# Routing of the expert layer: one selection matrix for both parts of the rows, the low part on VectorE

### What does this kernel compute?

```python
def rmsnorm(x, g):
    xf = x.astype(jnp.float32)
    y = xf * lax.rsqrt(jnp.mean(xf * xf, axis=-1, keepdims=True) + EPS)
    return (y * g.astype(jnp.float32)).astype(x.dtype)

def swiglu(t, wg, wu, wd):
    return (jax.nn.silu(t @ wg) * (t @ wu)) @ wd

def moe_swiglu(h, router_w, wg, wu, wd):       # 8 experts, 2 per token, 1792 wide
    t = h.reshape(B * S, D)
    logits = (t @ router_w).astype(jnp.float32)
    top_v, top_i = lax.top_k(logits, TOP_K)
    top_w = jax.nn.softmax(top_v, axis=-1)
    gates = jnp.sum(jax.nn.one_hot(top_i, N_EXPERTS) * top_w[..., None], axis=1)
    out = jnp.zeros((B * S, D), jnp.float32)
    for e in range(N_EXPERTS):
        out = out + gates[:, e:e + 1] * swiglu(t, wg[e], wu[e], wd[e])
    return out

x = x + moe_swiglu(rmsnorm(x, norm_ffn[1]), ...)
return rmsnorm(x, norm_final)
```

### What was edited?

One float16 selection matrix, with 1/4 in place of 1, serves both parts of the rows; the normed rows of the expert layer are four times as large to make up for it. The low part of the rows is written by VectorE straight as float16, and the subtraction on GpSimd and the scaled copy on ScalarE are gone. Places count from 1, which drops one step. The top two are carried through to the picks block by block, ahead of the second block's scaling. The gap between the top two is taken on GpSimd; Tanh and a dummy Silu come before the gather on ScalarE. The high parts of chunks 1 and 2 are made earlier. The number of jobs is computed first; the gate columns and the list of further jobs move into the first job, behind chunk 3. TensorE has three stretches of dummy matmuls. The two loads of gains wait for a later event. Declarations of tiles and semaphores are left out below.

```diff
@@ -42,7 +42,7 @@
 CHUNK = 2048
 FW = 256
 MASKED = -1e30
-LIFT = 4096.0
+LIFT = 4.0
 
 
 def trunk(nc, x, positions, norm_mix, w_in, conv_w, conv_b, lru_wa, lru_ba, lru_wx, lru_bx,
...
@@ -576,6 +577,7 @@
             with sp.Fori(0, E) as i:
                 job(i, i)
             sp.wait_ge(jobs_ready, 1)
+            sp.wait_ge(job_list_ready, 1)
             last = sp.value_load(jobs[0:1, 0:1], min_val=E - 1, max_val=E - 1 + MORE)
             with sp.If(last > E - 1):
                 with sp.Fori(E, last + 1) as i:
@@ -607,11 +609,12 @@
             pool.iota(i8[:], pattern=[[1, E]], base=0, channel_multiplier=0,
                       allow_small_or_imprecise_dtypes=True).then_inc(constants_made, 1)
 
-            def rms(k):
+            def rms(k, lift=1.0):
 
                 for b in range(NB):
                     pool.wait_ge(squares_summed, NB * k + b + 1)
-                    step(pool.tensor_scalar(mean[:, b:b + 1], ssq[:, b:b + 1], 1.0 / D, EPS, ALU.mult, ALU.add))
+                    step(pool.tensor_scalar(mean[:, b:b + 1], ssq[:, b:b + 1], 1.0 / (D * lift ** 2), EPS / lift ** 2,
+                                            ALU.mult, ALU.add))
                     pool.tensor_tensor(rstd[:, b:b + 1], mean[:, b:b + 1], mhalf[:, 0:1], ALU.pow).then_inc(rstd_ready, 1)
 
...
@@ -649,7 +652,7 @@
                     step(pool.tensor_copy(rw_parts[:, :, 0, :], rw_scaled))
                     pool.tensor_tensor(rw_parts[:, :, 1, :], rw_scaled, rw_parts[:, :, 0, :].bitcast(F32),
                                        ALU.subtract).then_inc(router_split, 1)
-                    pool.wait_ge(lru_done, 2 * DEPTH)
...
-                rms(2 * l + 1)
-
-            for b in range(NB):
-                pool.wait_ge(parts_made, b + 1)
-                pool.tensor_tensor(left[:, b, :], xn[:, b, :], xg[0][:, b, :], ALU.subtract).then_inc(part_subtracted, 1)
+                rms(2 * l + 1, LIFT if l else 1.0)
+
+            pool.wait_ge(top_ready, 1)
+            step(pool.tensor_tensor(dif[:].unsqueeze(2), top[:, :, 0:1], top[:, :, 1:2], ALU.subtract))
+            pool.tensor_tensor(dif[:], dif[:], rstd[:], ALU.mult).then_inc(gap_ready, 1)
             rms(2 * DEPTH)
 
 
@@ -861,20 +864,31 @@
                     norm_split(1, 16)
                     dense(act_dense_ops(act, lambda s: nth(f0, DENSE_ORDER.index(("gu", s, 1))) + 1), lambda c: hi(f0, c))
 
-            for b in range(NB):
-                act.wait_ge(mixer_added, NB + b + 1)
-                square(b)
+            def input_high(b):
+
                 for j in range(2):
                     act.wait_ge(input_turned, 12 + 2 * b + j + 1)
                     act.activation(act_hi[:, 4 * j:4 * j + 4, b * P:(b + 1) * P],
                                    bank[2 * b + j][:].rearrange("p (k n) -> p k n", k=4), ACT.Copy).then_inc(input_hi_made, 1)
-            for b in range(NB):
+
+            def high_rows(b):
+
                 act.wait_ge(block_normed, NB * 3 + b + 1)
-                act.activation(xg[0][:, b, :], xn[:, b, :], ACT.Copy).then_inc(parts_made, 1)
+                act.activation(xg[0][:, b, :], xn[:, b, :], ACT.Copy).then_inc(high_rows_made, 1)
+
+            act.wait_ge(mixer_added, NB + 1)
+            square(0)
+            input_high(0)
             hi(EXPERT0, 1)
-            for b in range(NB):
-                act.wait_ge(part_subtracted, b + 1)
-                act.activation(xg[1][:, b, :], left[:, b, :], ACT.Copy, scale=LIFT).then_inc(parts_made, 1)
+            high_rows(0)
+            input_high(1)
+            act.wait_ge(mixer_added, NB + 2)
+            square(1)
+            hi(EXPERT0, 2)
+            act.wait_ge(gap_ready, 1)
+            act.activation(tw[:, 0, :], dif[:], ACT.Tanh, scale=0.5 / LIFT).then_inc(top_weight_steps, 1)
+            high_rows(1)
+            act.activation(idle[:], mhalf[:, 0:1], ACT.Silu)
 
             def unit_ops(j):
                 return act_unit_ops(act, DENSE_U + UNITS * j, DENSE_U + UNITS * j,
@@ -899,7 +913,7 @@
                 if not isinstance(j, int):
                     act.wait_ge(scatter_done, j)
                 act.activation(sel_t[:], bank[7][:, 0:NB * P].rearrange("p (b n) -> p b n", b=NB),
-                               ACT.Copy).then_inc(scatter_matrix_ready, 1)
+                               ACT.Copy, scale=LIFT).then_inc(scatter_matrix_ready, 1)
 
             def job(i, more):
                 job_rest(unit_ops(i), lambda c: hi(EXPERT0, c, i=i), lambda: None,
@@ -910,9 +924,7 @@
                               lambda: None, lambda: matrix(i + 1))
 
             gathered(0)
-            act.wait_ge(gap_ready, 1)
-            act.activation(tw[:, 0, :], dif[:], ACT.Tanh, scale=0.5).then_inc(top_weight_steps, 1)
-            job_start(unit_ops(0), lambda c: hi(EXPERT0, c) if c > 1 else None, lambda: None, lambda: None,
+            job_start(unit_ops(0), lambda c: hi(EXPERT0, c) if c > 2 else None, lambda: None, lambda: None,
                       lambda: matrix(0))
             act.wait_ge(jobs_ready, 1)
             last = act.value_load(jobs[0:1, 0:1], min_val=E - 1, max_val=E - 1 + MORE)
@@ -1197,39 +1209,41 @@
                 dve.scalar_tensor_tensor(out=xn[:, b, :], in0=xs[:, b, :], scalar=rstd[:, b:b + 1], in1=gain_row[:],
                                          op0=ALU.mult, op1=ALU.mult).then_inc(block_normed, 1)
 
+            def low_rows(b):
+
+                dve.wait_ge(high_rows_made, b + 1)
+                dve.tensor_tensor(xg[1][:, b, :], xn[:, b, :], xg[0][:, b, :], ALU.subtract).then_inc(low_rows_made, 1)
+
             def top_two(b):
 
                 dve.wait_ge(logits_made, b + 1)
                 step(dve.tensor_reduce(lg[:, b, :], bank[4 + b][:, 0:2 * E].rearrange("p (w e) -> p e w", w=2), AX, ALU.add))
-                return dve.max(top[:, b, :], lg[:, b, :])
+                dve.max(top[:, b, :], lg[:, b, :]).then_inc(top_found, 1)
+                dve.wait_ge(top_found, b + 1)
+                if b:
+                    dve.sem_inc(top_ready, 1)
+                step(dve.max_index(topi[:, b, :], top[:, b, :], lg[:, b, :]))
+                step(dve.tensor_copy(topf[:, b, 0:TOP_K], topi[:, b, 0:TOP_K]))
+                step(dve.tensor_tensor(oh[:, :, b, :], i8[:].unsqueeze(1).to_broadcast([P, TOP_K, E]),
+                                       topf[:, b, 0:TOP_K].unsqueeze(2).to_broadcast([P, TOP_K, E]), ALU.is_equal))
+                dve.tensor_tensor(pick[:, b, :], oh[:, 0, b, :], oh[:, 1, b, :], ALU.add).then_inc(picks_ready, 1)
 
             input_low(0)
+            dve.wait_ge(ffn_gain_in, 16)
+            norm_rows(0)
             dve.wait_ge(used, FIRST["mix", 1] + MIX_CHUNKS)
             add_sums(bk, 1, mixer_added)
-            dve.wait_ge(ffn_gain_in, 16)
-            norm_rows(0)
+            low_rows(0)
             input_low(1)
-            step(top_two(0))
+            top_two(0)
+            top_two(1)
             norm_rows(1)
-            step(top_two(1))
-            for b in range(NB):
-                ins = dve.max_index(topi[:, b, :], top[:, b, :], lg[:, b, :])
-            step(ins)
-            step(dve.tensor_copy(topf, topi))
-            for b in range(NB):
-                for k in range(TOP_K):
-                    ins = dve.tensor_scalar(oh[:, k, b, :], i8[:], topf[:, b, k:k + 1], None, ALU.is_equal)
-            step(ins)
-            dve.tensor_tensor(pick[:], oh[:, 0], oh[:, 1], ALU.add).then_inc(picks_ready, 1)
-            step(dve.tensor_tensor(dif[:].unsqueeze(2), top[:, :, 0:1], top[:, :, 1:2], ALU.subtract))
-            dve.tensor_tensor(dif[:], dif[:], rstd[:], ALU.mult).then_inc(gap_ready, 1)
 
             dve.wait_ge(places_summed, 1)
-            dve.wait_ge(picks_ready, 1)
+            dve.wait_ge(picks_ready, NB)
             over, upto = (jb[:, k, :] for k in range(2))
             step(dve.scalar_tensor_tensor(out=place[:, :, 0:E], in0=bank[7][:, 0:NB * E].rearrange("p (b e) -> p b e", b=NB),
                                           scalar=1.0, in1=pick[:], op0=ALU.add, op1=ALU.mult))
-            step(dve.tensor_scalar(place[:, :, 0:E], place[:, :, 0:E], -1.0, None, ALU.add))
 
             def gate_columns():
 
@@ -1247,21 +1261,22 @@
 
             def matrix(j):
 
-                if not isinstance(j, int):
+                if isinstance(j, int):
+                    at = place[:, :, j]
+                else:
+                    at = cur[:, 0, :]
                     dve.wait_ge(selection_turned, j)
-                for b in range(NB):
-                    ins = dve.tensor_copy(cur[:, 0, b:b + 1], place[:, b, bass.ds(j, 1)])
-                ins.then_inc(slots_ready, 1)
-                dve.wait_ge(slots_ready, j + 1)
-                for b in range(NB):
-                    ins = dve.tensor_scalar(sel[:, b, :], slot, cur[:, 0, b:b + 1], None, ALU.is_equal)
+                    for b in range(NB):
```

(98 more changed lines are left out.)

### Where does the old version spend its time?

How to read it: one execution, slowest core, us unless ns; L and a number is a source line. 1 busy time by engine, 2 the same in 40 slices (tenths; PEclk the granted TensorE clock), 3 DMA queues, 4 the chain that set the end, 5 groups by cost and what they waited for, 6 DMA issues and landing times.

```text
span 933.7 us, 13145 instructions
## 1 busy us (share of the span) xinstructions
PE 888.1 (95%) x4538; PEld 747.0 (80%) x4538; DVE 719.5 (77%) x843; ACT 582.8 (62%) x645; POOL 60.5 (6%) x87
## 2 busy tenths in 40 slices
PE   7998899999999998968999999999999999999995
PEld 6986788888887997756888888888888888888884
DVE  5777644454545686678999999899999999998985
ACT  7567544433333459366776767777777767777673
POOL 2132000000000107220000000000000000000001
PEclk9999999999999999979999999999999999999998
DMA  9608355555553533518999999999999999999971
GB/s 312 237 1 282 136 184 201 183 197 183 172 172 117 176 125 92 180 47 280 358 349 346 357 342 345 358 336 353 349 333 362 347 351 344 348 355 354 333 246 45
DMA packets 174654, 237.81 MB, mean 255 GB/s; under 512 B 9894, under 2 KB 149260, under 8 KB 174620
## 3 DMA queue, kind: packets, MB, share of 16 engines
q1 hardware_dynamic: 174156, 236.23, 74.5%
q0 software_dynamic: 320, 1.08, 0.4%
q10 hardware_dynamic: 144, 0.04, 0.0%
HBM read 236.28 MB, written 1.05 MB: 254 GB/s over the span
## 4 chain that ended last, share of the span: by engine, by line
PE 89%; DVE 4%; ACT 4%; issue 1%; POOL 1%; ACTq 0%; POOLq 0%; DVEq 0%
PE bank L1369 27%; PE bank L1371 27%; PE bank L1370 27%; PE bank L1743 2%; PE bank L1436 1%; ACT pr L810 1%; ACT xn L687 1%; PE bank L1754 1%; PE bank L1755 1%; DVE w_lo L936 1%; PE bank L1392 1%; DVE xs L945 0%; ACT w_hi L683 0%; DVE xn L1197 0%; DVE xn L941 0%
## 5 line engine op out<-in xcount | busy, mean ns | idle before, releaser
L936 DVE TENSOR_TENSOR w_lo<-raw,w_hi 128x2048 fp32r<-128x2048 f32 (+3 forms) x224 | 507.1, 2270 | 98.7 <-ACT w_hi L683 98.3
L683 ACT ACTIVATE w_hi<-raw 128x2048 fp32r<-128x2048 f32 (+3 forms) x224 | 425.1, 1902 | 98.1 <-PE bank L1371 97.5
L1369 PE MATMUL bank<-w_hi,act_lo 128*128 128x512 f32 (+1 forms) x720 | 283.4, 394 | 15.3 <-DVE act_lo L1117 5.9
L1371 PE MATMUL bank<-w_hi,act_hi 128*128 128x512 f32 (+1 forms) x720 | 280.8, 390 | 0.0
L1370 PE MATMUL bank<-w_lo,act_hi 128*128 128x512 f32 (+1 forms) x720 | 280.4, 389 | 0.0
L1369 PEld LDWEIGHTS bank<-w_hi,act_lo 128*128 128x128 f32 x720 | 135.9, 189 | 45.3 <-issue 13.4
L1371 PEld LDWEIGHTS bank<-w_hi,act_hi 128*128 128x128 f32 x720 | 136.1, 189 | 27.5
L1370 PEld LDWEIGHTS bank<-w_lo,act_hi 128*128 128x128 f32 x720 | 136.0, 189 | 26.3
L1369 PE MATMUL bank<-w_hi,sm_lo 128*128 128x512 f32 (+1 forms) x336 | 135.6, 404 | 0.0
L1371 PE MATMUL bank<-w_hi,sm_hi 128*128 128x512 f32 (+1 forms) x336 | 130.8, 389 | 0.0
L1370 PE MATMUL bank<-w_lo,sm_hi 128*128 128x512 f32 (+1 forms) x336 | 129.9, 387 | 0.0
(11 more groups left out here) (231 smaller groups left out, 817.8 us busy)
## 6 DMA issues: line engine op xcount, KB each, us to landing
raw<-in_expert_w_gate SPq DMA_DIRECT2D x112, 512.0 KB, 5.2
raw<-in_expert_w_up SPq DMA_DIRECT2D x112, 512.0 KB, 6.5
raw<-in_expert_w_down SPq DMA_DIRECT2D x112, 512.0 KB, 5.4
raw<-in_dense_w_gate SPq DMA_DIRECT2D x22, 512.0 KB, 3.8
raw<-in_dense_w_up SPq DMA_DIRECT2D x22, 512.0 KB, 4.8
raw<-in_dense_w_down SPq DMA_DIRECT2D x22, 512.0 KB, 4.3
raw<-in_w_in SPq DMA_DIRECT2D x16, 512.0 KB, 6.2
raw<-in_w_out SPq DMA_DIRECT2D x16, 512.0 KB, 4.9
```

The costliest lines, as they stand in the source:

```text
L683: act.activation(w_hi[:, split_slot(first, c), 0:width], raw[:, raw_slot(first, c), 0:width], ACT.Copy).then_inc(hi_made, 1)
L936: dve.tensor_tensor(w_lo[:, s, 0:width], raw[:, raw_slot(first, c), 0:width], w_hi[:, s, 0:width].bitcast(F32), ALU.subtract).then_inc(lo_ ...
L1369: pe.matmul(o, a_l, b_h, start=start, stop=False, **k)
L1371: return pe.matmul(o, a_h, b_h, start=False, stop=stop, **k)
```

### What were the times without the change?

| what | value |
|---|---|
| time, median of 3 | 935.37 us (933.1 to 935.54) |
| the profiled execution, its own time and its span | 935.46 us, 933.7 us |
| TensorE busy | 888.1 us (95%) |
| VectorE busy | 719.5 us (77%) |
| ScalarE busy | 582.8 us (62%) |
| GpSimd busy | 60.5 us (6%) |
| chain that ended last | TensorE 89%, VectorE 4%, ScalarE 4% |
| bytes moved | 237.81 MB, mean 255 GB/s |

### What was predicted before the run?

TensorE was taken to set the pace in the expert jobs, so savings during routing come off whole. Gains of 3.4 + 3.35 + 1.6 = 8.4 us take 935.4 to 927.0 us, range 924.0 to 930.3.

### Faster or slower?

The edit hardly moved the run time (-0.21%).

| | before | changed |
|---|---|---|
| median of 11 runs | 935.08 us | 932.89 us |
| lowest to highest | 933.1 to 935.64 | 931.97 to 934.21 |
| profiled execution, its own time and span | 935.46, 933.7 us | 932.08, 930.3 us |

The ratio is 0.9979, 95% interval 0.997 to 0.9988: faster by 2.2 us, where 8.4 us were forecast.

A forecast was written before the change was run, and what follows sets the result against it.

The forecast's parts named there:

- The start of the first product: Up to the gather: first expert product at about 410.2 us instead of 413.63, 3.4 us gained.
- The wait at chunk 3 and the clock after it: First job: TensorE's wait of 3.35 us for the fourth weight chunk goes, plus 1.6 us of lost clock.
- The step that failed: First job: gate columns and job list follow the fourth chunk, so the wait of 3.35 us there goes.
- The way to the other side that was named: Before the gather: second block's high rows held until after 408.5 us, first products at half clock, 936.5 us; slower 0.02.
- The dummy matmuls: On TensorE: extra dummy matmuls fill gaps and may keep the clock, 0.5 through the gather; little counted, no size given.

The follow-up runs named there:

- the one small step: Changed kernel without the list of further jobs, but with one small VectorE step and its wait before the loop of jobs: 929.39 us, ratio 0.9916.

### Why the forecast of 8.4 us was wrong by three quarters

**The main cause.** Small VectorE steps, the gate columns and the list of further jobs, were taken from ahead of weight chunk 3. They were not taken off the path: they were put between the low parts of chunks 5, 6 and 7 of the same job, where there was no room for them. VectorE finished chunk 5 at 423.66 us, and TensorE wanted chunk 7 at 430.94. In these 7.28 us VectorE had to do 0.83 us of hidden-unit work, 1.2 us of gate columns, the 2.29 us of chunk 6, 2.55 us of the job list, 1.15 us of entry to the loop, and the 2.29 us of chunk 7: about 10 us, with overlaps, done at 433.65. TensorE stood still for 2.76 us and then ran at half clock for a while (matmuls of 0.63 us in place of 0.39), 4.6 us in all. With the job list left out and nothing else changed the kernel took 928.5 us, against 932.9 and 933.1 for the changed kernel in two other jobs, and with columns and list put back ahead of chunk 3, all work in place, 928.9 us. One count leaves out what scatters ahead of the changed code: from ScalarE's first square of the expert layer's norm to the end of the profiled execution.

| kernel | square to end, us |
|---|---|
| before | 543.2 |
| changed, two traces | 538.9 and 539.4 |
| changed, job list left out | 533.3 |
| changed, columns and list put back ahead of chunk 3 | 534.4 |
| before, with the move alone | 542.8 |

These are single traces: in the two changed ones the clock during and behind the gather alone makes 0.6 us of difference, and in the two with 533.3 and 534.4 us the gather ran at full clock, which is worth 1.0 us. With the columns and the list back in their old place the gain is 8.8 us, about the 8.4 that were forecast.

**The start of the first product: right.** The forecast had 3.4 us less up to the first expert product; the trace has 3.6, counted from the same square. The reason given, that GpSimd's two subtractions slow the VectorE steps that run beside them, is borne out by the rows: with them gone the row scaling fell from 3.07 to 1.28 us and the compares from 2.52 to 0.35. A part of the second fall is that two compares are left of four; two steps on 8 elements take 0.36 us with nothing beside them (at 419.21 us in the kernel before). In the kernel before, the subtraction ran from 400.02 to 402.14, and the scaling, begun at 400.15, ended at 403.22. That is 1.08 us after the subtraction, so nearly all of the 1.28 us that it takes alone came behind it. The Trainium skill, page "SBUF — State Buffer", section "Who interferes with whom", says that VectorE and GpSimd share one pair of ports as an exclusive lock, that a VectorE instruction with two inputs in SBUF contends for it with a GpSimd instruction that reads SBUF, and that the loser waits the other's instruction out. The rows of the scaling, which reads two tiles, agree.

**The wait at chunk 3 and the clock after it: right.** 3.35 us of waiting and 1.6 us of half clock were to go, 4.95 us; 5.2 us went. That a list of small steps was on the path there was read rightly. But the move was not needed for most of it. In the kernel before, the low part of chunk 2 itself came late, as VectorE waited 2.45 us for ScalarE's high part. In the changed kernel that part is made earlier, and the low part begins at once (the kernel before first, then the changed one):

```profile
416.60 2.29 DVE L936 TENSOR_TENSOR w_lo<-raw,w_hi 128x2048 fp32r<-128x2048 f32 x1 [2.45 <-ACT w_hi L683]
```

```profile
411.72 2.27 DVE L948 TENSOR_TENSOR w_lo<-raw,w_hi 128x2048 fp32r<-128x2048 f32 x1
```

With that, and the columns and the list left where they were, the wait ahead of chunk 3 was 0.72 us and the clock did not fall.

**The step that failed** is that the columns and the list "follow the fourth chunk. That wait goes". The wait did go. What failed is that the new place was taken to be free: the sum has no term for it, and it cost 4.6 us. No sum was made of VectorE's work against the time at which TensorE wants chunk 7, though the lengths of the work stood in the trace before: 2.29 us for a chunk, 0.4 us for each hidden-unit step, and 4.2 us from the first step of the columns to the last of the list, which are these rows:

```profile
418.81 0.16 DVE L1237 TENSOR_SCALAR tw<-tw 128x2 f32<-128x2 f32 x1
...
422.87 0.17 DVE L1335 TENSOR_SCALAR gg<-gg 128x6 f32<-128x6 f32 x1
```

The 1.15 us at the loop's entry stood in no row of the kernel before, where a long instruction came ahead of it. The kernel before with the columns and the list moved and nothing else changed took 937.9 us against 935.5, a ratio of 1.002: it lost its wait at chunk 3 and got one of 3.10 us at chunk 7. The forecast gave the end of the wait, with its half clock, 5 us; the move by itself was worth nothing.

**The way to the other side that was named**, the gap, the table load and Tanh holding back the second block's high rows until after 408.5 us, did not come about. The gather began at 405.80 us, behind 0.59 us of idle time that these high rows ended, so they were the last thing it waited for.

**The dummy matmuls** were counted for little. The second block's logits now ran at full clock, with a granted clock of 1.00 in place of 0.50 from 400 to 402 us and matmuls of 0.25 us in place of 0.35; no run shows whether the dummies or the earlier start did it. The gather's 32 matmuls still took 3.57 us at half clock in this profile. In another execution of the same kernel they took 2.24 us at full clock, behind a wait of 1.32 us, but there the clock fell a few matmuls into the first job, and the way from the first product to the first hidden unit took 13.20 us in place of 11.62.

**From 4.3 us in the traces to 2.2 us in the medians.** Counted from the same square to the end, the changed kernel is 4.3 us shorter. Its profiled execution lost 0.9 us of that ahead of the square. It began the matmuls at 304 us 0.60 us earlier than the kernel before, then ran nine of them at about 0.55 us in place of 0.35, at half clock, and was 0.88 us later at the tenth; these matmuls are the same in both kernels, and at the square the lag is 0.89 us. That leaves 3.4 us between the two profiled executions. The one of the changed kernel, 932.08 us, is among the shortest of its runs (931.97 to 934.21), and that of the kernel before, 935.46, among the longest (933.1 to 935.64), so some of the rest is scatter. Other traces reach the square at 390.66 to 393.66 us, which varies by more than the whole result.

**What stays open:** which share of the first 3.6 us belongs to GpSimd's subtractions and which to the new order of the picks; no run took them apart. What share of the 5.2 us the earlier high part would give without the new routing is open too.

### What carries over to other kernels?

Work that is taken from in front of one wait and put behind it is paid for at the next deadline of the same engine. Before counting the gain, add up what that engine must do between the two products it feeds, and compare it with the time the consumer takes: here 10 us of work against 7.3 us. A place with room can be seen as idle time of the engine: VectorE was idle for 1.95 us ahead of chunk 3, and the same steps cost 1.1 us there, against 4.6 us behind chunks 5 and 6. And here a short step right ahead of a loop whose bound is loaded from memory exposed 1.15 us of entry to the loop, which a long instruction of 2.29 us in its place hid.

### What did the runs show of the hardware that was not expected?

The entry to the loop, a load of the number of jobs and a branch on VectorE's sequencer, left VectorE idle for 1.15 us in each of the four traces (both of the changed kernel, the one small step, the move alone) in which such steps stood before it, and for no time where the 2.29 us of chunk 6 did (4.50 us for both chunks together).

TensorE's clock does not answer to the same wait in the same way each time. At 304 us, in code that both kernels share, TensorE waited 1.28 us for VectorE in both, after the same matmuls and the same waits of 1.54 and 0.69 us. In the changed kernel's profile the clock then fell, with matmuls of 0.55 us, and in the other it did not. In the changed kernel's second trace it did not fall there either, so the change alone does not decide it. The windows from 304 to 306 us, the kernel before first, then the changed one:

```profile
304.00:306.00 2.00, 1.19 (x6) 1.21 (x7) 2.00 (x6) 2.00 (x7) 0.00 (x0) 1.00 0.58 229
```

```profile
304.00:306.00 2.00, 1.79 (x5) 1.76 (x6) 2.00 (x7) 2.00 (x5) 0.00 (x0) 0.52 0.32 125
```

In the first job, the wait of 2.76 us at chunk 7 was followed by a fall of the clock and a loss of 1.86 us beyond the wait (1.93 in the second trace). Behind the longer one of 3.10 us, in the kernel before with the move alone, the granted clock stayed at 1.00, with matmuls of 0.40 us, and the loss beyond the wait was 0.46 us. The Trainium skill, page "TensorE: Matmul & The Clock Gate", Part 1, says that the number of matmuls that one kernel runs slow at its start varies from run to run with the phase of the hardware's activity monitor; these traces show the like in mid-kernel. The waits of 2.20 us (list ahead of chunk 6) and 3.35 us (the kernel before) were followed by falls too and cost 1.9 us each beyond themselves. So what such a wait costs beyond itself was 1.9 us where the clock fell and 0.5 where it did not.
